# One layer with a mixture of experts: the down projection of 128-column items with activations stationary and w_down moving

**Profile.** One profiled execution on the slowest core, in us unless ns is written; L12 is line 12 of the kernel. 1 busy time (PEld: TensorE's weight loads), 2 busy tenths in 40 slices (PEclk: granted clock), 3 DMA queues, 4 the chain that ended last, 5 costly groups with the idle time before them and its releaser, 6 DMA issues. The chain is left out here.

```text
span 2684.1 us, 43018 instructions
## 1 busy us (share of the span) xinstructions
PE 2470.5 (92%) x15846; PEld 2063.6 (77%) x15847; DVE 869.1 (32%) x2112; ACT 540.3 (20%) x1064; POOL 352.1 (13%) x398
## 2 busy tenths in 40 slices
PE   8978998994999889999999999999999999999697
PEld 4534665553767789989889899999999999999443
DVE  3335665443212112222223223222222322222264
ACT  4323554221010111111111111111111111111344
POOL 2000300122010110010111111111111112111011
PEclk9999999995999999999999999999999999999899
DMA  5000102004343456667778788889899999989540
GB/s 181 0 8 3 67 1 81 32 24 133 118 146 125 164 178 195 220 204 233 242 238 267 234 259 275 256 279 295 280 290 284 291 287 287 291 288 292 214 149 39
DMA packets 451244, 499.93 MB, mean 186 GB/s; under 512 B 31657, under 2 KB 433081, under 8 KB 450097
## 3 DMA queue, kind: packets, MB, share of 16 engines
q1 hardware_dynamic: 419680, 464.48, 53.5%
q0 software_dynamic: 31472, 34.15, 4.0%
HBM read 507.76 MB, written 59.08 MB: 211 GB/s over the span
## 5 line engine op out<-in xcount | busy, mean ns | idle before, releaser
L1474 PE MATMUL ps<-rowsT,raw 128*128 128x128 f32 (+6 forms) x8192 | 1099.7, 297 | 79.5 <-issue 79.5
L1474 PEld LDWEIGHTS ps<-rowsT,raw 128*128 128x128 f32 x8192 | 1051.0, 193 | 128.1 <-issue 88.6
L1474 PE MATMUL ps<-act_f,raw 128*128 128x128 f32 (+6 forms) x4096 | 583.0, 297 | 0.0
L1474 PEld LDWEIGHTS ps<-act_f,raw 128*128 128x128 f32 x4096 | 528.4, 191 | 23.6 <-issue 2.3
L1368 POOL DMA_INDIRECT y_choices<-y_out,idx_now x96 | 95.9, 999 | 1274.5 <-ACT y_out L1389 1222.2
L1420 DVE TENSOR_SCALAR yT<-ps,bias_now 128x128 f32<-128x128 f32 (+2 forms) x256 | 100.1, 392 | 478.3 <-PE ps L1474 477.6
L1405 ACT ACTIVATE sig<-gate 128x256 f32<-128x256 f32 (+2 forms) x128 | 61.7, 482 | 920.7 <-DVE gate L1443 920.7
L1449 DVE TENSOR_SCALAR up<-ps,bias_now 128x128 f32<-128x128 f32 (+2 forms) x256 | 100.3, 392 | 437.1 <-PE ps L1474 437.1
L1443 DVE TENSOR_SCALAR gate<-ps,bias_now 128x128 f32<-128x128 f32 (+2 forms) x256 | 100.3, 392 | 372.5 <-PE ps L1474 368.8
L1380 ACT ACTIVATE rowsT<-ps 128x128 f32<-128x128 f32 (+2 forms) x264 | 80.5, 313 | 681.1 <-PE ps L1484 680.0
L511 PE MATMUL ps<-ring,work 128*128 128x512 f32 (+1 forms) x384 | 159.2, 572 | 1.7 <-DVE ring L393 1.7
(11 more groups left out here) (271 smaller groups left out, 1664.2 us busy)
## 6 DMA issues: line engine op xcount, KB each, us to landing
raw<-in_w_gate_up SPq DMA_DIRECT2D x262, 1024.0 KB, 5.3
raw<-in_w_down SPq DMA_DIRECT2D x128, 1024.0 KB, 5.6
choices<-y_choices SPq DMA_DIRECT2D x8, 2048.0 KB, 8.1
xa<-in_x SPq DMA_DIRECT2D x16, 512.0 KB, 10.2
ring<-in_w_in SPq DMA_DIRECT2D x4, 1440.0 KB, 16.1
ring<-in_w_out SPq DMA_DIRECT2D x2, 2048.0 KB, 11.2
h_rows<-ring SPq DMA_DIRECT2D x8, 512.0 KB, 2.6
late_weights<-in_w_ple_gate SPq DMA_DIRECT2D x8, 512.0 KB, 6.0
```

Of the source, the lines that this page charges most:

```text
L1474: last = nc.tensor.matmul(bank[:, 0:n], raw[u % RAW][:, k, c * P:(c + 1) * P], x[:, k, 0:n], start=(k == 0), stop=(k == KD - 1))
```

**Starting point.**

- time, median of 3 runs: 2696.62 us (2685.61 to 2702.41)
- the profiled execution: 2686.11 us, its span 2684.1 us
- mean granted TensorE clock: 0.967
- TensorE busy: 2470.5 us, 92%
- VectorE, ScalarE, GpSimd busy: 869.1, 540.3, 352.1 us
- DMA: 499.93 MB, mean 186 GB/s

**Computes.**

```python
D_MODEL = 1024; N_EXPERTS = 32; TOP_K = 4; D_EXPERT = D_MODEL
SWIGLU_LIMIT = 7.0; SWIGLU_ALPHA = 1.702

def expert_block(args):
    e, xb = args
    gu = xb @ w_gate_up[e] + b_gate_up[e]
    g, u = jnp.split(gu, 2, axis=-1)
    g = jnp.minimum(g, SWIGLU_LIMIT)
    u = jnp.clip(u, -SWIGLU_LIMIT, SWIGLU_LIMIT)
    act = (u + 1.0) * (g * jax.nn.sigmoid(SWIGLU_ALPHA * g))
    return act @ w_down[e] + b_down[e]
...
y = jax.ops.segment_sum(y_rows * row_w[:, None], row_tok, num_segments=N)
```

**Modification.** In items of 128 columns the down product has `act_f` (128 tokens x 128 of F) stationary and a 1 MB unit of `w_down` moving, 256 columns at a time, in banks 6 and 7. Its result is rows of y, so the transposes of y, `yT` and ScalarE's copies are left out there. VectorE adds a bias row to each bank of 512 columns and writes `y_out`. That row, one for each expert, is loaded as 4 KB to each of the 128 partitions once an item, in wide items too, behind the load of unit 8. The wide items compute as before.

```diff
--- before.py
+++ after.py
@@ -1210,7 +1210,7 @@
             yield from by_span(eng, cls, spans[1:])
 
 
-def experts(nc, m, late, w_gate_up, w_down, p, w_ple_gate, w_ple_proj):
+def experts(nc, m, late, w_gate_up, w_down, b_down, p, w_ple_gate, w_ple_proj):
 
 
 
@@ -1246,6 +1246,7 @@
         y_read = sem("y_read")
         y_stored = sem("y_stored")
         y_free = sem("y_free")
+        down_bias_loaded = sem("down_bias_loaded")
 
         raw = [sb(f"raw{r}", [P, KD, 256]) for r in range(RAW)]
         rows = sb("rows", [P, CH, D])
@@ -1256,6 +1257,7 @@
         act_f = sb("act_f", [P, KF, CT])
         yT = sb("yT", [P, 3, CT])
         y_out = sb("y_out", [P, CH, D])
+        down_bias = sb("down_bias", [P, D])
         block = ctx.enter_context(nc.Block())
 
 
@@ -1307,6 +1309,10 @@
 
                     unit_used(sp, i, u - RAW)
                     load_unit(u % N_UNITS, this if u < N_UNITS else after)
+                    if u == RAW + 2:
+                        sp.wait_ge(y_read, i * 2 + 1)
+                        sp.dma_start(down_bias[:, :], b_down.rearrange("l e n -> (l e) n")[bass.ds(this, 1), :]
+                                     .broadcast_to([P, D])).then_inc(down_bias_loaded, 16)
 
 
             with sp.Fori(0, KD) as i:
@@ -1322,6 +1328,8 @@
             n_items = sp.value_load(m.items[0:1, 3 * TAB:3 * TAB + 1], min_val=E, max_val=MAX_ITEMS)
             for r in range(RAW):
                 sp.wait_ge(unit_loaded[r], n_items * (16 * N_UNITS // RAW) + 16)
+            sp.sem_inc(m.mark, 1)
+            sp.wait_ge(down_bias_loaded, n_items * 16)
             sp.sem_inc(m.mark, 1)
 
         @block.gpsimd
@@ -1406,9 +1414,10 @@
                                      scale=ALPHA).then_inc(sigmoid_ready, 1)
                     for k in range(KD):
                         rows_out(i * KD + KD, k, n)
-                        if k == 5:
+                        if k == 5 and n > P:
                             y_part(i, 0, n)
-                    y_part(i, 1, n)
+                    if n > P:
+                        y_part(i, 1, n)
 
         @block.vector
         def _(dve):
@@ -1461,8 +1470,18 @@
                                         ALU.mult).then_inc(act_ready, 1)
 
                         dve.wait_ge(act_ready, i * half + pair + 1)
-                    for d in range(KD):
-                        down_out(i, d, n)
+                    if n > P:
+                        for d in range(KD):
+                            down_out(i, d, n)
+                    else:
+                        dve.wait_ge(down_bias_loaded, i * 16 + 16)
+                        dve.wait_ge(y_free, i + 1)
+                        for half_of_row in range(2):
+                            part = slice(half_of_row * 512, (half_of_row + 1) * 512)
+                            dve.wait_ge(down_psum, i * KD + 4 * half_of_row + 5)
+                            v.tensor_tensor(y_out[:, 0, part], m.bank(6 + half_of_row), down_bias[:, part],
+                                            ALU.add).then_inc(y_read, 1)
+                        dve.sem_inc(down_read, KD)
 
         @block.tensor
         def _(pe):
@@ -1474,6 +1493,38 @@
                     last = nc.tensor.matmul(bank[:, 0:n], raw[u % RAW][:, k, c * P:(c + 1) * P], x[:, k, 0:n],
                                             start=(k == 0), stop=(k == KD - 1))
                 return last
+
+            def rows_product(u, ks):
+
+
+                d = u - GU_UNITS
+                for k in ks:
+                    last = nc.tensor.matmul(m.bank(6 + d // 2)[:, d % 2 * 256:(d % 2 + 1) * 256], act_f[:, k, 0:P],
+                                            raw[u % RAW][:, k, :], start=(k == 0), stop=(k == KF - 1))
+                return last
+
+            def narrow_down(i):
+                for pair in range(KF // 2 - 1):
+                    pe.wait_ge(act_ready, i * (KF // 2) + pair + 1)
+                    rows_product(GU_UNITS, (2 * pair, 2 * pair + 1))
+                pe.wait_ge(rows_gathered, i * (16 * CH) + 32 * CH)
+                pe.wait_ge(gate_read, i * KF + KF + 2)
+                for k in range(2):
+                    transpose_rows(k, P)
+                pe.wait_ge(act_ready, i * (KF // 2) + KF // 2)
+                rows_product(GU_UNITS, (KF - 2, KF - 1)).then_inc(down_psum, 2)
+                for k in range(2, KD):
+                    u = GU_UNITS + k // 2
+                    pe.wait_ge(rowsT_ready, i * KD + KD + k - 1)
+                    transpose_rows(k, P)
+                    if k % 2 == 0:
+                        unit_here(i, u)
+                        rows_product(u, range(KF // 2))
+                    else:
+                        rows_product(u, range(KF // 2, KF)).then_inc(down_psum, 2)
+                    if k == KD - 2:
+                        pe.reg_load(class_reg, m.items[0:1, bass.ds(i + (TAB + 1), 1)])
+                pe.sem_inc(yT_psum, KD)
 
             def unit_here(i, u):
                 pe.wait_ge(unit_loaded[u % RAW], i * (16 * N_UNITS // RAW) + 16 * (u // RAW + 1))
@@ -1530,6 +1581,9 @@
                             product(bank, u, c, rowsT, range(KD), n).then_inc(done, 1)
 
                 unit_here(i, GU_UNITS)
+                if n == P:
+                    narrow_down(i)
+                    continue
                 for c in range(2):
                     pe.wait_ge(down_read, i * KD + c + 1)
                     for pair in range(KF // 2 - 1):
@@ -1821,7 +1875,7 @@
             attention(nc, m, w_out, w_out_loaded, w_out_scaled)
             output_and_router(nc, m, x, w_out_scaled, attn_post_g, ffn_pre_g, w_router)
         late = LateWeights(nc, ctx, m)
-        experts(nc, m, late, w_gate_up, w_down, p, w_ple_gate, w_ple_proj)
+        experts(nc, m, late, w_gate_up, w_down, b_down, p, w_ple_gate, w_ple_proj)
         combine_and_embed(nc, m, late, ffn_post_g, b_ple_gate, ple_norm_g, out)
```

**Forecast.** TensorE was taken to bound the 128-column items: 0.3 us from down products, 0.65 from six transposes and 0.7 at the end make 1.7 us an item, 29 us over 17; less 4 us of stalls, 2671 us, range 2650 to 2692.

**Effect.** The edit saved 2.3% of the run time.

The changed kernel takes 2633.21 us (median of 4 runs, 2626.25 to 2637.88) against 2694.24 us for the kernel before (median of 4, 2685.61 to 2702.41): a ratio of 0.9766, 95% interval 0.9745 to 0.9787. That is 61 us less, where 25 were forecast. The profiled execution took 2626.25 us, its span 2624.7 us.

The account below looks back on a forecast made before the run.

Parts of the forecast that it names:

- I keep the gap: At the end of each 128-column item: 1.07 us of issue gap stays, 0.7 us of the 1.89 us goes.
- The products: Down products of each 128-column item: 128 instructions, 14.3 us, become 64 of 256 columns, about 218 ns each, 14.0 us.
- The stalls: Waits for weight loads in 128-column items, with DMA 0.92 busy at 289 GB/s: 4 us of the 29 given back.
- The count: 17 items of 128 columns in the last 770 us or so of the expert stage, each saving 1.7 us.

**Why the prediction was wrong.**

The direction and the bound were right: TensorE sets the pace in the items of 128 columns, and the kernel became faster. But 25 us less was forecast, 2671 us with a range down to 2650, and 61 us less came, 2633.21 us.

**The main cause of the measured gain** is TensorE's tail at the end of each of the 18 items of 128 columns. Before, two transposes of y stood behind the last products, the second of them waited for VectorE's copy of the last block, and then 1.07 us of issue gap lay bare before the next item's first product: 1.78 us from the end of the last transpose of rows (2075.19) to the next item (2076.97). After the change this is 0. Of the 3.17 us that an item became shorter (46.46 to 43.29), the tail is 1.78, and 0.10 more came back in the products of gate and up (28.68 us before, 28.58 after). The six other transposes of y are 0.65 (0.11 each), the down products 0.53 (14.38 to 13.85 by the rows of one item), and the first two transposes of rows 0.12. Three runs show that the last wait makes the gap. With a wait for TensorE's own last product put back at the item's end, and all else as in the changed kernel, the period rose from 43.29 to 45.00 us and the kernel from 2633.21 to 2663.03 us. With a wait for VectorE's addition there instead, the gap was back too and the kernel took 2702.25 us. With weights stationary as before but the transposes of y and their waits left out, the period was 44.10 us, the kernel took 2656.56 us, and less than 0.1 us of the gap was left between the repeated items, with products of 128 columns.

**"I keep the gap"** was the step that failed most. The prediction took 0.7 us for the tail and left 1.07 us of issue gap as a fixed price of going from one item to the next. It isn't one. In the kernel before and in the two kernels with a wait put back, the next item's first product came 1.44 to 1.51 us after the last wait was fulfilled, from the third item of 128 columns on, whatever was waited for. The trace of before showed that TensorE's last transpose waited for VectorE; what had to be asked was how much work would still be queued when the last wait is fulfilled. In the changed kernel no wait stands behind the last eight products, 1.73 us of work, and the way to the next item is hidden under them. That term was 0.7 and measured 1.8 to 1.9 us an item, which over 17 items is some 20 us of the 35 us between the forecast gain of 25 and the 60 us that the two traces show. The prediction also read the last two transposes as waiting for VectorE, where only the second did; that doesn't change its sum.

**The second item of 128 columns** wasn't in the sum. Its gap fell from 5.45 to 1.27 us, and as the clock no longer fell behind it, 1.7 us more came back in its products (30.59 us before, 28.85 in undisturbed items). With the wait for the own last product put back the gap was 5.03 us again. So it moves with the same wait, but with the transposes of y alone left out it was still 4.43 us. Why such a gap is long at all was not settled: gaps of 5.5 to 6.5 us also stand ahead of the second item of 176 columns, the second of 136 and both of 144, in code that is the same in all six kernels.

**The products** were forecast at 218 ns for 256 columns, 0.3 us less an item. They took 216 ns. By the rows of one item the down products went from 14.38 to 13.85 us, 0.53 us less. The reading was right: at 128 columns one instruction takes 112 ns, so half the number of twice the width saves little, and the swap by itself is a small part of the gain. The Trainium skill, "TensorE: Matmul & The Clock Gate", section "Wait — 56ns, not 53.3ns?", puts a matmul at full clock at its columns over 2.4 GHz and some 2.5 ns. Two such passes for each float32 instruction would be an estimate of 112 ns at 128 columns and 218 at 256; the trace agrees on the first and reads 216 on the second.

**The stalls** that were to take 4 of 29 us back came to less than 1 us. The prediction took the DMA's busy share of 0.92 at 289 GB/s as the measure of a limit, which would lie near 315 GB/s. The changed kernel moved 323 GB/s at a share of 1.01 with TensorE busy in all of 200 us, and with the bias row loaded twice it was 332 GB/s at 1.03, with the same 43.29 us period. The Trainium skill, "DMA: Bandwidth & Descriptors", section "Where 436 GB/s comes from", names about 358 GB/s as the limit of HBM for each core (a stack's rate halved); the rates of these two stretches stay below, and no run looked for the limit itself. One stall came after all, a wait of 0.60 us for gathered rows that cost 0.82 us, once in the 18 items; with the bias row loaded twice the same item waited 0.89 us. The two kernels without bias rows have no such wait in these items; whether the bias rows cause it no run isolates.

**The count**: 18 items, not 17, have 128 columns, over some 840 us and not 770. That is 3 us of the miss.

By the two traces: 6.0 us from the start of the first item of 128 columns to that of the second, 51.7 us over the next sixteen (3.17 each, and 1.7 more in the second item, less the stall of 0.8), 1.9 us from the start of the last: 59.7 us with rounding, against the 61 us of the medians.

**What to carry to other kernels.**

In this kernel the issue gap at an item's end was a price of the last wait, not of the loop: look what the engine waits for last, when that is fulfilled, and whether enough of its own work is then queued to cover the way through the branches. It need not be another engine that is waited for; a wait for the engine's own last product had the same 1.45 us. A change that takes the last wait out of the end of an item can be worth more than the work that it removes. A DMA busy share near 1.0 does not show that the next half megabyte costs time; whether the consumer has idle time in front of a load does.

**What the runs showed of the hardware.**

- A gap can cost more than its length. With TensorE waiting for VectorE at the item's end, 2.17 us were idle, and behind 13 of 16 of these gaps the granted clock fell (0.57 in a stretch of 4 us at the start of the item), which cost 1.6 us more an item; behind the other three it did not. Behind gaps of 1.07 and 1.45 us in the repeated items it stayed at full clock. So one added wait took back all of the change's 61 us: 2702.25 us.
- TensorE's instruction stream crosses the branches to the next item without a visible gap when eight products of 216 ns are queued. With the queue run dry the next item's first product starts 1.44 to 1.51 us after the last wait is fulfilled, for a wait for VectorE as for one for TensorE's own product. The idle bracket reads 1.07 us where a transpose still runs in that time, and 1.45 us where nothing does.
- The DMA busy share reads above 1 (1.01 and 1.03), with the period unchanged.
